# HGRN projections of heads 2 to 7 in pairs of units, seven block products for eight, with the orders of VectorE and ScalarE rearranged

## The chip, the core and the metric

The kernel runs on one core of one Trainium2 chip. The metric is the device time of one execution in microseconds, the median of three runs. Of the core's engines this text uses TensorE (PE; its weight loads are PEld), VectorE (DVE), ScalarE (ACT), GpSimd (POOL) and SyncE (SP), which here only issues transfers. PSUM is the memory that TensorE writes its sums to; it has eight banks of 128x512 float32.

## What is computed

Two transformer blocks in a row on 1024 tokens of width 1024, all in float32. The change is inside the first block's mixer, in its input projection:

```
def _hgrn2_mixer(h, w_in, lower_bound, out_norm, w_out):
    proj = h @ w_in
    q, f, i, g = jnp.split(proj, 4, axis=-1)
    log_f = jnp.logaddexp(jnp.log(lb), jnp.log1p(-lb) + jax.nn.log_sigmoid(ff))
    k = (1.0 - lb) * jax.nn.sigmoid(-ff)
    qf = jax.nn.silu(q.astype(jnp.float32)) * (HGRN_HEAD_DIM ** -0.5)
    o = _hgrn2_chunk_scan(heads(qf), heads(k), heads(i.astype(jnp.float32)), heads(log_f))
    o = o * lax.rsqrt(jnp.mean(o * o, axis=-1, keepdims=True) + NORM_EPS)
    o = o.reshape(b, s, D_MODEL) * out_norm.astype(jnp.float32) * jax.nn.silu(g.astype(jnp.float32))
    return o.astype(h.dtype) @ w_out
```

There are 8 heads of width 128. Before it stands an RMS norm, behind it the residual, an MLP with squared ReLU, and then a second block of the same kind with a convolution and a retention mixer.

## The kernel before

**Products in three parts.** Every float32 factor is split into a high and a low part; a product is high*high + low*high + high*low, so one 128x128 weight block times 512 tokens is three matmuls (L955 to L957). Activations are kept transposed, 8 tiles of 128 features by 1024 tokens. A *unit* is one 128-wide column block of a weight matrix, 8 weight tiles. A unit times one half of the tokens is 8*3 = 24 matmuls of 128x512; a unit is 48. GpSimd makes the parts of each unit's weights (`split_unit`), SyncE loads the raw ones.

**The HGRN stage.** Units 3n, 3n+1, 3n+2 are value, forget (key) and query of head n. TensorE runs iterations n = 0 to 9 (`hgrn_iteration`): in iteration n it projects head n and does the scan's small matmuls of the two heads before it, the *newer* n-1 and the *older* n-2. The scan of a head is a chain of *side steps*, each a group of 128x128 matmuls into one of two PSUM pairs (side_ps), taken in turn; a step may start when VectorE or ScalarE has taken what stood in its pair two steps before. In order they are: L0 to L6 (levels of the intra-chunk scores, newer head), L7 (last level, older head), and of the older head v (turn the values), k (turn the keys), kv (chunk states), o (outputs), back (turn the outputs back). `HG_ORDER` has the order in an iteration: v, L7, L0, k, L1, kv, L2, L3, o, L4, L5, L6, back.

**What a level needs.** Level m+1 on TensorE needs level m to have gone through two engines: when TensorE has finished L m, VectorE multiplies keys and queries by the decays (`grow`, L1931, 1024 elements a row) and writes the scores (L1953), ScalarE gathers the next operand in two ACTIVATEs (L2896, L2897), then TensorE may start. L0 of a head needs its query done: projected, scaled by the inverse norm (L1979), sigmoid (ACT L2942), multiplied by it (L1989, `second(4)` and `second(5)`, one for each half of the tokens).

**Where the steps stand.** `mids[j]` is called in the middle of product j (there are six in an iteration, three units by two halves) and `ends[j]` behind it. So TensorE's queue is: 12 matmuls, a side step, 12 matmuls, a side step, and so on. The order of each engine is written out by hand and static; heads 4 to 7 run in a loop of two iterations.

**The pairing that block 2 already has.** From unit 6 of its input projection on, block 2 takes two units together (`paired`). The upper half of the contraction (4 of 8 feature tiles) is done by one level of Winograd's form of Strassen's method: seven products (`seventh`, 2 feature tiles, 6 matmuls each) in place of eight. The other 4 tiles are plain (`plain`, 12 matmuls). The seven are P1 (A11 B11), P5 (S1 T1), P2 (A12 B21), P6 (S2 T2), P3 (S4 B22), P7 (S3 T3), P4 (A22 T4): S are sums of weight blocks, made by GpSimd, T sums of activation blocks, made once. Four PSUM banks, called u, v, w, z, take them; ScalarE copies partial sums out (in_copy, L3388, to `in_c`), VectorE adds them up (L1787, L1797), and TensorE waits for the copies (`copied`) before it writes on. `then("P2")` and the like are the places between products where side steps can stand.

The profile's lines that matter are L955 to L957 (plain products), L1008, L1014, L1096 (side steps), L1931, L1953, L1921 and L1941 (levels on VectorE), L2016 and L2020 (chunk states), L1989 (query times sigmoid), L2896 and L2897 (gathers), L2908 (value taken from PSUM), L706 and L710 (weight parts on GpSimd), L1787, L1797, L3388 (the pairs' sums in block 2).

## Time and profile before

| | |
|---|---|
| median of three runs | 2268.04 us (2267.93 to 2269.16) |
| profiled execution's own time | 2269.89 us |
| its span, first to last instruction | 2268.1 us |
| granted TensorE clock, mean | 0.999 |
| PE busy | 2255.4 us, 99% |
| DVE busy | 1639.1 us, 72% |
| ACT busy | 898.2 us, 40% |
| POOL busy | 1202.4 us, 53% |

The profile is of one execution. A busy engine is one that executes an instruction; matmuls overlap, so a matmul's length (0.39 us for 128x512) is not its share of TensorE's time, which is the distance to the next start. Times in the rows are microseconds from the start of the span. The HGRN stage's iterations 2 to 7, which the change is about, run from 85.7 to 376.9 us.

### The profile page before, as it was taken

The page shows a single profiled execution, that of the slowest core. Times are in us where ns is not written, and L with a number is a line of the kernel's source. Part 1 is how long each engine was busy: PE and PEld are TensorE (multiplying, and loading weights), DVE is VectorE, ACT ScalarE, POOL GpSimd, SP SyncE. Part 2 cuts the span into 40 slices and gives each one's busy share as a digit, 9 for nine tenths or more (in the row PEclk, how much of TensorE's full clock was granted, in tenths as well). Part 3 has the DMA queues.
Part 4 walks back from the last instruction along what each step waited for, and adds up shares of the span by engine and source line. Part 5 has one row for each costly group of instructions (what it writes and reads, how often), then busy time and mean ns, then how long its engine had stood idle before and what let it go on. Part 6 is the DMA issues. An engine that isn't in the chain of part 4 may idle for free.

```text
span 2268.1 us, 32503 instructions
## 1 busy us (share of the span) xinstructions
PE 2255.4 (99%) x10798; PEld 1886.9 (83%) x10798; DVE 1639.1 (72%) x2304; ACT 898.2 (40%) x1467; POOL 1202.4 (53%) x1357
## 2 busy tenths in 40 slices
PE   9999999999999999999999999999999999999998
PEld 7888888888888888888888888888888888888887
DVE  7666666856778778776666777666787787787766
ACT  5233333324535434443432224322453454344433
POOL 4332323234566566656546665764556665666562
PEclk9999999999999999999999999999999999999999
DMA  4101110124264555455313211112335545554553
GB/s 158 38 29 38 29 37 28 38 75 148 93 210 147 181 185 200 140 195 187 112 56 113 73 38 38 56 56 93 130 131 186 208 143 185 185 190 146 198 197 140
DMA packets 59722, 273.82 MB, mean 121 GB/s; under 512 B 7152, under 2 KB 10352, under 8 KB 41712
## 3 DMA queue, kind: packets, MB, share of 16 engines
q1 hardware_dynamic: 58512, 269.99, 34.8%
q10 hardware_dynamic: 1120, 2.65, 0.3%
q8 instruction: 54, 0.88, 0.2%
q14 instruction: 36, 0.29, 0.0%
HBM read 210.75 MB, written 61.87 MB: 120 GB/s over the span
## 4 chain that ended last, share of the span: by engine, by line
PE 93%; DVE 3%; DVEq 1%; POOL 1%; ACT 1%; DMA 1%; issue 0%; SPq 0%; POOLq 0%; ACTq 0%
PE prod_ps L955 10%; PE prod_ps L957 10%; PE prod_ps L956 10%; PE prod_ps L1221 8%; PE prod_ps L1223 8%; PE prod_ps L1222 8%; PE side_ps L1221 7%; PE side_ps L1223 7%; PE side_ps L1222 7%; PE side_ps L1096 2%; PE side_ps L1008 2%; PE prod_ps L1647 2%; PE prod_ps L1649 2%; PE prod_ps L1648 2%; PE prod_ps L1635 2%; PE prod_ps L1637 2%
## 5 line engine op out<-in xcount | busy, mean ns | idle before, releaser
L955 PE MATMUL prod_ps<-operand_hi,w_hi 128*128 128x512 f32 x984 | 393.0, 399 | 2.5 <-DVE operand_lo L1824 1.6
L957 PE MATMUL prod_ps<-operand_hi,w_lo 128*128 128x512 f32 x984 | 384.5, 391 | 0.0
L956 PE MATMUL prod_ps<-operand_lo,w_hi 128*128 128x512 f32 x984 | 383.5, 390 | 0.0
L706 POOL CAST w_hi<-w_raw 128x1024 fp32r<-128x1024 f32 x59 | 64.8, 1099 | 467.0 <-PE prod_ps L957 409.4
L751 POOL TENSOR_TENSOR w_lo<-w_raw,w_hi 128x256 fp32r<-128x256 f32 x168 | 155.4, 944 | 128.3 <-ACT w_hi L3045 127.6
L710 POOL TENSOR_TENSOR w_lo<-w_raw,w_hi 128x256 fp32r<-128x256 f32 x236 | 216.7, 948 | 4.7
L955 PEld LDWEIGHTS prod_ps<-operand_hi,w_hi 128*128 128x128 f32 x984 | 185.1, 188 | 39.8 <-DVE operand_lo L1824 2.1
L957 PEld LDWEIGHTS prod_ps<-operand_hi,w_lo 128*128 128x128 f32 x984 | 184.8, 188 | 40.1
L956 PEld LDWEIGHTS prod_ps<-operand_lo,w_hi 128*128 128x128 f32 x984 | 185.2, 188 | 35.7
L751 POOL TENSOR_TENSOR w_lo<-w_s,w_hi 128x256 fp32r<-128x256 f32 x168 | 129.1, 772 | 141.9 <-ACT w_more_hi L3053 116.5
L2256 DVE TENSOR_TENSOR x_res<-prod_ps,x_res 128x512 f32<-128x512 f32 x130 | 89.0, 684 | 95.0 <-PE prod_ps L1223 95.0
L3045 ACT ACTIVATE w_hi<-w_raw 128x512 fp32r<-128x512 f32 x114 | 71.1, 628 | 190.4 <-PE side_ps L1223 78.7
L2256 DVE TENSOR_TENSOR x_res<-side_ps,x_res 128x512 f32<-128x512 f32 x182 | 122.4, 683 | 27.4 <-PE side_ps L1223 23.3
L3049 ACT ACTIVATE w_hi<-w_s 128x512 fp32r<-128x512 f32 x114 | 72.0, 631 | 162.6 <-DVE w_s L2140 162.6
L751 POOL TENSOR_TENSOR w_s_lo<-w_s,w_more_hi 128x256 fp32r<-128x256 f32 x168 | 123.8, 758 | 0.0
L2241 DVE TENSOR_TENSOR wino_lo<-wino,wino_hi 128x1024 fp32r<-128x1024 f32 x78 | 110.5, 1429 | 11.4 <-ACT wino_hi L3116 9.3
L3053 ACT ACTIVATE w_more_hi<-w_s 128x512 fp32r<-128x512 f32 x114 | 71.9, 633 | 86.7 <-DVE w_s L2150 86.7
L1931 DVE TENSOR_TENSOR hgrn_kq<-hgrn_kq,hgrn_decay 128x1024 f32<-128x1024 f32 x48 | 59.3, 1235 | 50.8 <-PE side_ps L1096 49.1
L2896 ACT ACTIVATE hgrn_mixed<-hgrn_kq 128x256 f32<-128x256 f32 x56 | 23.8, 425 | 170.3 <-DVE hgrn_kq L1931 126.1
L751 POOL TENSOR_TENSOR w_a_lo<-w_raw,w_more_hi 128x256 fp32r<-128x256 f32 x84 | 69.4, 826 | 37.3 <-ACT w_more_hi L3056 37.3
L2140 DVE TENSOR_TENSOR w_s<-w_s,w_raw 128x256 f32<-128x256 f32 x114 | 78.2, 686 | 8.5
L3116 ACT ACTIVATE wino_hi<-wino 128x1024 fp32r<-128x1024 f32 x78 | 80.9, 1055 | 4.6 <-DVE wino L2245 2.9
(450 smaller groups left out, 6336.8 us busy)
## 6 DMA issues: line engine op xcount, KB each, us to landing
w_raw<-stream SPq DMA_DIRECT2D x202, 512.0 KB, 3.7
x_park<-x_res SPq DMA_DIRECT2D x45, 1024.0 KB, 8.3
x_res<-x_park SPq DMA_DIRECT2D x45, 1024.0 KB, 6.8
swapped<-op_park SPq DMA_DIRECT2D x39, 1024.0 KB, 5.1
op_park<-swapped SPq DMA_DIRECT2D x6, 1024.0 KB, 7.9
x_in<-x_t SPq DMA_DIRECT2D x16, 256.0 KB, 5.6
x_res<-x_t SPq DMA_DIRECT2D x8, 512.0 KB, 4.6
end_park<-x_res SPq DMA_DIRECT2D x4, 1024.0 KB, 4.3
```

The costliest lines, as they stand in the source:

```text
L710: low = nc.gpsimd.tensor_tensor(w_lo[:, slot, ks], w_raw[:, slot, ks], w_hi[:, slot, ks].bitcast(F32), ALU.subtract)
L751: return nc.gpsimd.tensor_tensor(dst, src, high.bitcast(F32), ALU.subtract)
L955: nc.tensor.matmul(into, w_h, a_h, start=(k == 0), stop=False)
L956: nc.tensor.matmul(into, w_h, a_l, start=False, stop=False)
L957: last = nc.tensor.matmul(into, w_l, a_h, start=False, stop=(k == KT - 1))
L1221: nc.tensor.matmul(into, w_h, a_h, start=first and kk == 0, stop=False, skip_group_check=not first)
L1222: nc.tensor.matmul(into, w_h, a_l, start=False, stop=False, skip_group_check=not first)
L1223: mm = nc.tensor.matmul(into, w_l, a_h, start=False, stop=kk == 1, skip_group_check=not first)
L2140: nc.vector.tensor_tensor(made[:, 2:4], made[:, 0:2], raw[:, 0:2], ALU.subtract).then_inc(w_sum, 1)
L2241: nc.vector.tensor_tensor(op_lo[op][:], src, op_hi[op][:].bitcast(F32), ALU.subtract).then_inc(s_ready, 1)
L2256: nc.vector.tensor_tensor(x_res[:, m, tokens(half)], src, x_res[:, m, tokens(half)], ALU.add).then_inc(down_taken, 1)
L3116: nc.scalar.activation(op_hi[op][:], src, ACT.Copy).then_inc(s_high, 1)
```

## The change

**Units in pairs.** The 18 units of heads 2 to 7 become 9 pairs and run through `paired`, which now takes its semaphores and tiles from a record (`PairedStage`), one for block 2 (`in2`) and a new one for the HGRN stage (`in1`). Each pair is 7*6 + 4*12 = 90 matmuls where two units were 96. The loop over heads 4 to 7 is written out. For each pair ScalarE gets 4 copies from PSUM (L3122) and 4 ACTIVATEs that make high parts of the weights and their sums (L3145, L3151, L3157, L3159), VectorE gets 3 additions with PSUM (L1930) and one without (L1917). GpSimd makes the sums of weights and their low parts (`split_paired`) in place of `split_unit`.

**T operands.** T1 to T4 are made in iteration 1: on VectorE 8 SCALAR_TENSOR_TENSORs of 128x512 (L2290) and 4 low parts of 128x1024 (L2297), on ScalarE 4 scalings of 128x512 and 4 high parts of 128x1024. x_in lies in another order of tiles, so that those that they need are not written over. T4 lies where the operand of feature tiles 0 and 1, second half, was. Those are loaded again (2 transfers of 256 KB on SP's queue, before the load of unit U_G1+2) and split again at the end of iteration 7; TensorE waits for them (`b12_back`) at the second product of iteration 8.

**Orders.** In TensorE's queue the side steps move to the places between the products of a pair, three pairs for two heads. For odd heads the turn of the values and L7 now stand behind the second product (`ends`), no longer in the middle of the first one. On VectorE the key is no longer scaled by (1-lb)*128^-0.5; the factor 128^-0.5 (1-lb) goes to the query, so `second` is now two SCALAR_TENSOR_TENSORs of 128x256 (L2143) for one TENSOR_TENSOR of 128x512, and the TENSOR_SCALAR of 128x1024 (L2064) goes. L6 of even iterations writes the scores before `grow`.

```diff
+            def two_heads(n):
+
+                steps = [hgrn_steps(n + k, k) for k in range(2)]
+                mids, ends = steps[0][0] + steps[1][0], steps[0][1] + steps[1][1]
+                for p in range(3):
+                    m0, m1, m2, m3 = mids[4 * p:4 * p + 4]
+                    e0, e1, e2, e3 = ends[4 * p:4 * p + 4]
+                    paired(in1, (3 * n - U_PAIRED1) // 2 + p,
+                           {"P2": m0, "c11": e0, "P6": m1, "c12": e1, "P7": m2, "c22": e2, "P4": m3, "c21": e3})
...
+                elif n % 2 == 0:
+                    mids = [turn_v_and_last_level, turn_k, chunk_kv, None, lambda: newer_level(4), lambda: newer_level(5)]
+                    ends = [lambda: newer_level(0), lambda: newer_level(1), lambda: newer_level(2), third_level_then_out,
+                            None, sixth_level_then_back]
+                else:
+                    mids = [None, lambda: newer_level(0), kv_then_second_level, lambda: newer_level(3), None, None]
+                    ends = [turn_v_and_last_level, keys_then_first_level, None, out_then_fourth_level,
+                            lambda: newer_level(5), sixth_level_then_back]
...
-            for n in range(1, 4):
-                hgrn_iteration(n, n % 2)
-            with pe.Fori(2, HEADS1 // 2) as i:
-                hgrn_iteration(i * 2, 0, i=i)
-                hgrn_iteration(i * 2 + 1, 1, i=i)
+            hgrn_iteration(1, 1)
+            for n in range(2, HEADS1, 2):
+                two_heads(n)
...
+                if 2 <= n < HEADS1:
+                    level(par, LEVELS - 1)
+                    group(0)
+                    newer_level(0)
+                    if par:
+                        group(1)
+                        newer_level(1)
+                    else:
+                        first_pair_of(u)
+                        newer_level(1)
+                        group(1)
+                    states()
+                    newer_level(2)
+                    group(2)
+                    newer_level(3)
+                    if par:
+                        first_pair_of(u + 1)
+                    group(3)
+                    finish_keys()
+                    newer_level(4)
+                    norm_factor(n - 1)
+                    group(4)
+                    newer_level(5)
+                    normed(n)
+                    if not par:
+                        first_pair_of(u + 2)
+                    newer_level(6)
+                    second(4)
+                    if n == HEADS1 - 1:
+                        low_12()
+                    group(5)
+                    second(5)
+                    return
...
+            def odd_iteration(n, j):
+                take_v(n)
+                q_sigmoid(n - 1, 1)
+                in_high_more(in1, j)
+                newer_gather(n, 1)
+                take_k(n)
+                copy_p1(in1, j)
```

With these lists TensorE's queue for an even head n and head n+1 is, a number being a run of projection matmuls: first pair 18, v L7, 12, L0, 6, k, 18, L1, 6, kv, 12, L2, 18, L3 o; second pair 18, L4, 18, L5, 18, L6 back, 18, v' L7', 6, L0', 12, k' L1'; third pair 18, kv' L2', 18, L3', 18, o' L4', 18, L5', 18, L6' back'. A stroke marks iteration n+1, whose newer head is n.

The first place where the prediction looks is VectorE's order around the query of head 2, whose tile is hgrn_kq_78 (head 1's is hgrn_kq_79), from the end of iteration 2 to L0 of head 2. Before:

```order
L1989 TENSOR_TENSOR hgrn_kq_78<-hgrn_kq_78,sig 128x2x2x128 [waits q_sig]
L1979 TENSOR_TENSOR hgrn_kq_78<-prod_ps,inv_rms 128x2x2x128 [waits prod]
L1989 TENSOR_TENSOR hgrn_kq_78<-hgrn_kq_78,sig 128x2x2x128 [waits q_sig]
L1931 TENSOR_TENSOR hgrn_kq_79<-hgrn_kq_79,hgrn_decay_88 128x2x8x64 [waits side_done]
L1932 TENSOR_TENSOR hgrn_decay_89<-hgrn_decay_88 128x8
L1953 COPY_PREDICATED hgrn_scores_81<-masks,side_ps 128x4x64 x2
L1921 TENSOR_TENSOR hgrn_kq_78<-hgrn_kq_78,hgrn_f 128x4x2x128 [waits side_done]
L1941 TENSOR_TENSOR hgrn_scores_80<-side_ps,ident 128x1024
L1811 TENSOR_TENSOR hgrn_v_t_77<-prod_ps,inv_rms 128x512 [waits prod]
```

The same stretch in the changed kernel:

```order
L1930 TENSOR_TENSOR in_c_215<-prod_ps,in_c_215 128x512 [waits in1_prod]
L2131 TENSOR_TENSOR hgrn_kq_78<-in_c_215,inv_rms 128x2x2x128
L2143 SCALAR_TENSOR_TENSOR hgrn_kq_78<-hgrn_kq_78,lb,sig 128x2x128 [waits q_sig]
L2143 SCALAR_TENSOR_TENSOR hgrn_kq_78<-hgrn_kq_78,lb,sig 128x2x128
L2076 TENSOR_TENSOR hgrn_kq_79<-hgrn_kq_79,hgrn_decay_88 128x2x8x64 [waits side_done]
L2077 TENSOR_TENSOR hgrn_decay_89<-hgrn_decay_88 128x8
L2100 COPY_PREDICATED hgrn_scores_81<-masks,side_ps 128x4x64 x2
L1930 TENSOR_TENSOR in_c_216<-prod_ps,in_c_216 128x512 [waits in1_prod,in1_copied]
L1954 TENSOR_TENSOR hgrn_v_t_77<-in_c_216,inv_rms 128x512
L2066 TENSOR_TENSOR hgrn_kq_78<-hgrn_kq_78,hgrn_f 128x4x2x128 [waits side_done]
L2088 TENSOR_TENSOR hgrn_scores_80<-side_ps,ident 128x1024
```

The value group of the next head (an addition and a scaling) now stands ahead of L0's `grow` (L2066), where before it stood behind L0's scores, and the query's scaling has an addition ahead of it.

The second place is ScalarE's order at the same time: from the gather for L7 to the gather for L1 of head 2. L2927 takes the outputs back, L2908 takes the turned values, L2942 is the sigmoid of the query. Before:

```order
L2896 ACTIVATE hgrn_mixed<-hgrn_kq_79 128x4x64 [waits level_fed]
L2897 ACTIVATE hgrn_mixed<-hgrn_kq_79 128x4x64
L2927 ACTIVATE hgrn_o<-side_ps 128x1024 [waits side_done]
L2942 ACTIVATE sig<-hgrn_kq_78 128x512 [waits evac]
L2908 ACTIVATE hgrn_v<-side_ps 128x1024 [waits side_done]
L2896 ACTIVATE hgrn_mixed<-hgrn_kq_78 128x256 [waits level_fed]
L2897 ACTIVATE hgrn_mixed<-hgrn_kq_78 128x256
```

In the changed kernel (L3181 takes the values, L3207 is the sigmoid):

```order
L3199 ACTIVATE hgrn_o<-side_ps 128x1024 [waits side_done]
L3169 ACTIVATE hgrn_mixed<-hgrn_kq_79 128x4x64 [waits level_fed]
L3170 ACTIVATE hgrn_mixed<-hgrn_kq_79 128x4x64
L3122 ACTIVATE in_c_216<-prod_ps 128x512 [waits in1_used,in1_prod]
L3181 ACTIVATE hgrn_v<-side_ps 128x1024 [waits side_done]
L3207 ACTIVATE sig<-hgrn_kq_78 128x512 [waits in1_used]
L3157 ACTIVATE in_more_hi<-in_s_211 128x512 [waits in1_sum]
L3159 ACTIVATE in_more_hi<-w_raw 128x256 [waits prod]
L3169 ACTIVATE hgrn_mixed<-hgrn_kq_78 128x256 [waits level_fed]
```

The sigmoid of the query's second half now stands behind the turned values, and those behind a copy of a partial sum.

## Rows read from the trace of the kernel before

**Rows 1.** The page, part 1: busy us, share of the span, instructions.

```profile
PE 2255.4 (99%) x10798; PEld 1886.9 (83%) x10798; DVE 1639.1 (72%) x2304; ACT 898.2 (40%) x1467; POOL 1202.4 (53%) x1357
```

**Rows 2.** TensorE's waits from 0 to 700 us: total, times, longest.

```profile
PE prod_ps L955 <- DVE operand_lo L1824: 1.6, 1, 1.6
```

**Rows 3.** Busy time by stretch, two iterations: stretch, its us, each engine's busy.

```profile
191.72:240.25 48.53, 48.53 (x286) 42.39 (x285) 32.34 (x51) 16.34 (x28) 13.39 (x15) 1.00 0.12 33
240.25:288.78 48.53, 48.53 (x286) 42.39 (x285) 32.38 (x51) 16.33 (x28) 13.39 (x15) 1.00 0.11 33
```

**Rows 4.** TensorE's timeline: start, us, engine, line, operation, count.

```profile
246.59 1.07 PE L1096 MATMUL side_ps<-hgrn_kq,hgrn_mixed 128*128 128x128 f32 x8
247.41 0.48 PE L955 MATMUL prod_ps<-operand_hi,w_hi 128*128 128x512 f32 x1
...
250.26 1.72 PE L1008 MATMUL side_ps<-hgrn_v,hgrn_k_t 128*128 128x128 f32 x14
...
252.65 0.48 PE L955 MATMUL prod_ps<-operand_hi,w_hi 128*128 128x512 f32 x1
...
258.22 1.05 PE L1096 MATMUL side_ps<-hgrn_kq,hgrn_mixed 128*128 128x128 f32 x8
```

**Rows 5.** VectorE's timeline of one iteration: start, us; in brackets its idle time before.

```profile
234.53 1.23 DVE L1989 TENSOR_TENSOR hgrn_kq<-hgrn_kq,sig 128x512 f32<-128x512 f32 x1 [0.70 <-ACT sig L2942]
235.98 1.22 DVE L1931 TENSOR_TENSOR hgrn_kq<-hgrn_kq,hgrn_decay 128x1024 f32<-128x1024 f32 x1 [0.23 <-PE side_ps L1096]
...
237.36 0.78 DVE L1953 COPY_PREDICATED hgrn_scores<-masks,side_ps 128x256 f32<-128x256 uint8 x2
240.53 1.23 DVE L1921 TENSOR_TENSOR hgrn_kq<-hgrn_kq,hgrn_f 128x1024 f32<-128x1024 f32 x1 [2.40 <-PE side_ps L1008]
241.67 1.22 DVE L1941 TENSOR_TENSOR hgrn_scores<-side_ps,ident 128x1024 f32<-128x1024 f32 x1
...
247.70 1.34 DVE L1931 TENSOR_TENSOR hgrn_kq<-hgrn_kq,hgrn_f 128x1024 f32<-128x1024 f32 x1 [3.90 <-PE side_ps L1096]
...
252.36 0.28 DVE L2016 COPY hgrn_state<-side_ps 128x128 f32<-128x128 f32 x1
...
255.37 1.23 DVE L1931 TENSOR_TENSOR hgrn_kq<-hgrn_kq,hgrn_decay 128x1024 f32<-128x1024 f32 x1 [0.21 <-issue]
```

**Rows 6.** ScalarE's timeline at a gather and at the value's turn.

```profile
230.90 0.42 ACT L2896 ACTIVATE hgrn_mixed<-hgrn_kq 128x256 f32<-128x256 f32 x1 [2.80 <-DVE hgrn_kq L1931]
231.22 0.40 ACT L2897 ACTIVATE hgrn_mixed<-hgrn_kq 128x256 f32<-128x256 f32 x1
...
233.87 0.63 ACT L2942 ACTIVATE sig<-hgrn_kq 128x512 f32<-128x512 f32 x1 [1.29 <-DVE hgrn_kq L1979]
235.09 1.02 ACT L2908 ACTIVATE hgrn_v<-side_ps 128x1024 f32<-128x1024 f32 x1 [0.59 <-PE side_ps L1014]
```

**Rows 7.** TensorE's timeline: the value's turn and L0.

```profile
234.01 1.04 PE L1014 MATMUL side_ps<-ident,hgrn_v_t 128*128 128x128 f32 x8
...
238.55 1.95 PE L1008 MATMUL side_ps<-hgrn_kq 128*128 128x128 f32 x16
```

**Rows 8.** Block 2's paired stage, one stretch of a pair, columns as in rows 3.

```profile
1333.00:1357.00 24.00, 24.00 (x133) 20.68 (x132) 20.09 (x28) 6.26 (x10) 13.13 (x14) 1.00 0.15 44
```

**Rows 9.** Block 2's pair sums, tile in_c: duration ns min/median/max, first and last start.

```profile
L1787 DVE TENSOR_TENSOR in_c<-prod_ps,in_c x33: 676/691/693, 1293.3 to 1545.4; 128x512 f32<-128x512 f32 x33
...
L1797 DVE TENSOR_TENSOR in_c<-in_c,in_c x11: 640/1092/1229, 1302.6 to 1535.8; 128x512 f32<-128x512 f32 x11
```

**Rows 10.** Lines L1931, L1989 and L1874: duration ns min/median/max.

```profile
L1931 DVE TENSOR_TENSOR hgrn_kq<-hgrn_kq,hgrn_decay x48: 1215/1226/1635, 64.0 to 431.1; 128x1024 f32<-128x1024 f32 x48
L1989 DVE TENSOR_TENSOR hgrn_kq<-hgrn_kq,sig x16: 691/1227/1258, 47.1 to 380.1; 128x512 f32<-128x512 f32 x16
L1874 DVE SCALAR_TENSOR_TENSOR g_in<-g_in,gain,sig x10: 732/748/1521, 403.9 to 458.2; 128x512 f32<-128x512 f32 x10
```

**Rows 11.** GpSimd's timeline beside rows 5.

```profile
231.94 3.27 POOL L710 TENSOR_TENSOR w_lo<-w_raw,w_hi 128x256 fp32r<-128x256 f32 x4
```

More of the change, by code:

```diff
@@ L31 @@
 from contextlib import ExitStack
+from dataclasses import dataclass
 import numpy as np
@@ L2072, in hgrn_iteration, with in1_combine @@
                 second(5)
-                third(5)
+                if n == 1:
+                    in1_low(T4, 4)
+            def in1_combine(op, m, half, other):
+                if op == T1:
+                    dve.wait_ge(in1.scaled, 2)
+                for kk in range(2):
+                    last = nc.vector.scalar_tensor_tensor(
+                        in1.raw[op][:, kk], x_in[:, x_in_at[m + kk], tokens(half)], gain[:, G_MIX1, m + kk:m + kk + 1],
+                        in1.raw[other][:, kk], ALU.mult, ALU.subtract)
+                last.then_inc(in1.t_made, 1)
@@ L2973, in _, with q_sigmoid @@
-            for n in range(4):
-                hgrn_iteration(n, n % 2)
-            with act.Fori(2, HEADS1 // 2) as i:
-                hgrn_iteration(i * 2, 0, i=i)
-                hgrn_iteration(i * 2 + 1, 1, i=i)
+            def q_sigmoid(n, part):
+                q, par = 3 * n + 2, n % 2
+                half = halves_of(q)[part]
+                act.wait_ge(*written(q, half))
+                nc.scalar.activation(by_chunk(sig[:, half]), h_part(par, True, half), ACT.Sigmoid).then_inc(q_sig, 1)
@@ new lines, in f_sigmoids, with newer_gather, in1_high @@
+            def f_sigmoids(n, part):
+                unit, par = 3 * n + 1, n % 2
+                half = halves_of(unit)[part]
+                act.wait_ge(*written(unit, half))
+                f = h_part(par, False, half)
+                nc.scalar.activation(by_chunk(h_d[0][:, tokens(half)]), f, ACT.Sigmoid)
+                nc.scalar.activation(f, f, ACT.Sigmoid, scale=-1.0).then_inc(gates, 1)
+            def newer_gather(n, number):
+                gather((n - 1) % 2, n - 1, number)
+            def in1_high(op, made):
+                act.wait_ge(in1.t_made, made)
+                nc.scalar.activation(in1.hi[op][:], in1.raw[op][:], ACT.Copy).then_inc(in1.t_high, 1)
@@ new lines, in high_12, with first_iteration @@
+            def high_12():
+                act.wait_ge(x_12_back, 32)
+                act.wait_ge(prod, 2 * U_G1 - 2)
+                for m in range(2):
+                    nc.scalar.activation(hi[0][:, m, HALF:S], x_12[:, m], ACT.Copy, scale=gain[:, G_MIX1, m:m + 1]
+                                         ).then_inc(high_12_back, 1)
+            def first_iteration():
+                for part in range(NH):
+                    f_sigmoids(0, part)
+                for part in range(NH):
+                    q_sigmoid(0, part)
@@ L3709, in mlp_units, with pair_columns @@
         return units + [unit(w2, groups * WINO_K, m * P) for m in range(KT)]
-    blocks = [unit(*block) for block in blocks]
+    def pair_columns(blocks, first, end):
+        for n in range(first, end, 2):
+            columns = np.concatenate([w[:, col:col + P] for w, _, col in blocks[n:n + 2]], axis=1)
+            blocks[n:n + 2] = [pair_unit(columns, 0, 0), upper_unit(columns, X_WINO * P, 0)]
+        return [unit(*block) if isinstance(block, tuple) else block for block in blocks]
+    blocks = pair_columns(blocks, U_PAIRED1, U_G1)
     blocks += mlp_units(a["mlp_w1"][0], a["mlp_w2"][0], 0)
```

900 lines of the change are left out of this document (543 added, 357 removed).

## The prediction

> **What bounds the kernel now.** I read the page's busy shares first: PE 99%, DVE 72%, POOL 53%, ACT 40% [rows 1]. Then TensorE's waits over the first 700 us: they add up to a few microseconds, the longest 1.6 at the very start [rows 2]. Then the stretch of one iteration of the HGRN stage: 48.53 us, all of them busy on TensorE, with DVE at 32.3, ACT at 16.3 and POOL at 13.4 [rows 3]. So TensorE sets the pace, and 6 iterations of this are what the change touches. Busy alone does not say that TensorE is fed, so the timeline was read for distances from start to start: 12 projection matmuls between two side steps take 2.85 us (247.41 to 250.26), 24 take 5.57 (252.65 to 258.22) [rows 4]. A matmul is then 2.72/12 = 0.227 us, and each run costs 0.13 more for the change of kind. 144 matmuls in ten runs are 34.0 us, the side steps 14.5: sum 48.5, the whole iteration. There is no hidden idle time, and every matmul removed is worth 0.227 us, if what stands behind it is ready that much earlier.
>
> That is the question. A side step stands at a fixed place in TensorE's queue, and the engines that feed it have delays of their own. VectorE starts 0.04 us after TensorE's last matmul of a level ends (246.59 + 1.07 = 247.66, start 247.70) [rows 4, 5], a gather is 0.72 from its first start to its last end (230.90 to 231.62) [rows 6]. Level 2 to level 3: states and grow of L2 end at 255.37 + 1.23 = 256.60, gather to 257.4, and L3 starts at 258.22 [rows 4, 5]. So the slack of this chain is 0.8 us with 24 matmuls (5.57 us) between L2 and L3. The change puts 18 there.
>
> **What the change takes away.** 9 pairs lose 6 matmuls each: 54 * 0.227 = 12.3 us. In the new queue two heads have 18 runs (12 of 18, 3 of 12, 3 of 6 matmuls: 270) where two iterations had 20: 2 * 0.13 for each two heads, 0.8 in all. Together 4.3 us for two heads and 13.0 us for six. Side steps are the same in number.
>
> **What it adds beside TensorE.** On VectorE three additions from PSUM of 0.69 and one within SBUF of 0.64 to 1.23 for a pair [rows 9]: 3.2 us, 4.8 for a head; the key's scaling of 128x1024 (some 0.7) goes, the query's becomes two pieces. 32.3 + 4.6 = 37 of some 46.4 us, 80%. ScalarE gets 8 ACTIVATEs for a pair, about 0.6 each, on 16.3: no bound. GpSimd had 13.1 us for a pair in block 2 [rows 8] against 13.4 for an iteration before [rows 3], that is 39 for two heads in place of 27. Block 2 runs a whole pair in about 24 us with TensorE busy throughout [rows 8]; here a pair has 31. So the weights' parts are in time, and the four copies too: they cost nothing on the path. What they take is VectorE's slack.
>
> Wherever a duration is not shown in the trace, the bounds are these. The query's piece of 128x256 (SCALAR_TENSOR_TENSOR): the 128x512 one takes 0.73 to 1.52 [rows 10], so between 0.37 and 0.75 each alone and up to 1.5 beside GpSimd; I take 0.45. A scaling that now reads in_c in SBUF: 0.69 to 1.26, from L1989, which has the same size and two SBUF inputs [rows 10]; I take 0.75. L1931 takes 1.22, at worst 1.64 [rows 10].
>
> **The chains, walked through one pair of heads.** With runs of 6, 12 and 18 at 1.49, 2.85 and 4.21 and the side steps as they are, the period is 92.8 us. Time 0 is the first matmul of the first pair, and TensorE is taken not to stall before.
>
> *Chain A, to L0'.* v' starts at 52.7. ScalarE takes it 1.08 after (234.01 to 235.09) [rows 6, 7], 1.0 long, and only then comes the sigmoid, 0.63: 55.4. VectorE's two pieces: 0.9, 1.5 beside GpSimd. E = 56.3 to 56.9. L0' has its place at 55.8: late by 0.5 to 1.0. Before, this product ended at 235.76 and L0 started at 238.55 [rows 5, 7]. Putting v' later is what makes the sigmoid late, as ScalarE's order has it behind.
>
> *Chain B, L0' to L1'.* After E VectorE does L7' (235.98 to 238.14 and a drain: 2.4), the addition 0.79, the scaling 0.65 to 1.1, and then grow and scores of L0', 2.36 (240.53 to 242.89) [rows 5]; L1' uses the same PSUM pair as L0', so it also needs the scores taken. With 0.2 for drains and 0.05 to TensorE: E + 6.4 to E + 6.9. TensorE is there 5.2 after L0' starts (1.70 for L0', which is its 1.95 [rows 7] less the overlap of 0.25, then 2.85 and 0.7): A and B together make L1' late by 1.6 to 2.8, I take 2.1.
>
> *Chain C, kv' to L3'.* From the end of kv': 0.2, states 3.0 (252.36 to 255.37), grow 1.23 [rows 5], 0.03, gather 0.72 to 0.76, 0.05: 5.3. TensorE needs 0.82 + 4.21 = 5.03. Late by 0.3, firm, as no GpSimd work is due then.
>
> *Chain D, L1 to L3 in the even iteration.* L1's end + 4.05 (247.70 to 251.75, where the next starts), addition and scaling 1.4 to 1.9, states 3.0, grow 1.23, gather 0.8: at 28.4 to 29.1 against a place at 28.5, and the outputs behind it wait for L2's scores. 0 to 0.7, I take 0.3.
>
> *Chain E, L4 to back.* VectorE goes from L4 through the norm's sums, group 4 and L5 to `normed` without a pause in either iteration; my sums end 0.3 before the place or up to 0.9 behind in each. 0 to 1.5 for both, I take 0.4.
>
> Sum 3.1 us for two heads (1.9 to 5.3), 9.3 for six (5.7 to 16). Each first pair starts anew, for its L0 has 4 us to spare, so nothing adds up.
>
> **Once each.** Iteration 1: VectorE gets 8 pieces of 0.75 and four low parts of 1.2, 11 us. It idled there, as there is no older head, but L6, the second query half and three low parts end at about 95.1, and L0 of head 1 has its place at 94.3: 0.8 (0 to 2). The seam into iteration 8: splitting the reloaded tiles puts two pieces of 128x512 ahead of head 7's query: 0.3 (0 to 1). The reload itself is issued at P5 of the last pair, some 25 us before it is used, for 5.6 us: hidden.
>
> **The sum.** -13.0 + 9.3 + 0.8 + 0.3 = -2.6 us on the execution profiled, 2269.89 to 2267.3. That execution is 1.85 above the median of the runs, so 2268.04 - 2.6 = 2265.4 us.
>
> A row on contention, and a rule. L1989 takes 0.69 alone and 1.23 to 1.26 mostly [rows 10], and the slow ones stand beside GpSimd's work: at 234.53 GpSimd is still at its low parts (231.94 for 3.27) [rows 5, 11]. In my sum that is a surcharge on a few instructions. The Trainium skill, page "SBUF — State Buffer", section "SBUF: two separate sides", has it that VectorE with two SBUF inputs and GpSimd hold a shared port pair as an exclusive lock for the whole instruction, and the other fully blocks. The trace agrees in size: 0.54 more is most of one GpSimd piece. By this rule each such instruction that starts while GpSimd works waits for the rest of its piece, and GpSimd's busy time grows by half here; that is the third case below.
>
> **The rivals.**
>
> *Nearly the whole gain.* The chains are shorter than I made them: a few tenths each, and A falls away if the query's pieces cost under 0.4 and the sigmoid starts earlier. For it: block 2 shows the same machinery without a wait. Against it: block 2 has no chain of levels, and C needs no contention. The loss would be 0.8 for two heads and 0.5 at the start: -13.0 + 2.4 + 0.5 = -10.1, 2257.9. With half of my chains it is 2262.
>
> *Slower: GpSimd's work lies on VectorE's chain of levels.* Each grow, scaling and query piece between L4 and L1' (some 10 with two SBUF inputs) waits for a GpSimd piece at 0.54, 5.4 for two heads on top of 3.1, as VectorE has no pause there. From 5.5 us for two heads on it decides (3 * 5.5 = 16.5 against 13.0 + 4.5 - 1.1). It gives -13.0 + 25.5 + 1.1 = +13.6; with half of the waits, +5.5, 2273.5. For it: GpSimd 39 us for 27, VectorE at 80%. Against it: half of GpSimd's pieces fall into VectorE's waits for L1 and kv.
>
> *The gain is used up at the start.* A T operand comes late (P5 of the first pair has its place at 87.1, its low part is done at 86.1 to 87.0) and the head behind it with it: 3 us more, -2.6 + 3 = +0.4, 2268.4. Not doing what it says (fewer matmuls) I hold excluded: 90 are written out for a pair.
>
> **The numbers.** My forecast 0.45, nearly the whole gain 0.25, slower 0.15, used up at the start 0.15. A measurement of this kernel can tell about 0.2%, 4.5 us, from no change. Faster by more is under 2263.5: the second case and the lower quarter of mine, 0.37. Slower is over 2272.6: the third case, 0.14. The same 0.49. The range that holds 8 in 10 goes into both cases: 2258 to 2273; mine alone is 2262 to 2269.
>
> **What the changed profile would show.** Chain A and B: TensorE waiting at L1102 for the query product (L2143) in three places by 0.5 to 1.0, and at L1189 for the gather or the scores of L0' by 1 to 2. Chain C: L1189 waiting for L3169/L3170 by 0.3. One period of two heads (from L0 to L0 two iterations later) of 95.9 us; at 93 the second case is right, at 98.3 and more the third. TensorE's run of 18 matmuls at 4.21 would show the unit price right. L2143 at more than 0.75 each or L2076 at more than 1.3 in the mean would show that contention is larger than I have it. What would make me wrong above all: an earlier E.

## The result, and the profile after

The changed kernel takes 2276.8 us (median of 6 runs, 2275.0 to 2280.1); the kernel before, in the same series, 2268.2 (6 runs). The ratio is 1.0039, with a 95% interval of 1.0026 to 1.0051: 8.6 us slower, where 2.6 us faster was forecast and 2273.0 was the upper end of the range.

The page of the changed kernel, part 1, in the columns of [rows 1]:

```profile
PE 2247.2 (99%) x10744; PEld 1877.9 (83%) x10744; DVE 1694.0 (75%) x2363; ACT 939.2 (41%) x1549; POOL 1266.4 (56%) x1420
```

The 54 matmuls are gone, and TensorE is busy for 8.2 us less, but the span of this execution is 2273.3 us, 5.2 more than before. So TensorE now stands still. Its waits from 0 to 700 us say where. The kernel before had 1.6 [rows 2] and 1.5 us at the very start, which are here too, and nothing else over 0.5:

```profile
PE side_ps L1189 <- DVE hgrn_scores L2088: 4.6, 3, 1.6
PE side_ps L1102 <- ACT hgrn_v L3181: 3.0, 1, 3.0
PE side_ps L1102 <- DVE hgrn_kq L2143: 1.9, 3, 0.6
PE side_ps L1189 <- ACT hgrn_mixed L3170: 1.9, 2, 1.4
PE side_ps L1108 <- DVE o_keep L2045: 1.6, 4, 0.4
...
PE prod_ps L1049 <- POOL w_lo L801: 1.2, 1, 1.2
```

TensorE's timeline has them one by one (in brackets the idle time before and what ended it). First the start, then one period of two heads, and last the seam, where the unpaired units follow the last pair:

```profile
79.35 1.16 PE L1189 MATMUL side_ps<-hgrn_kq,hgrn_mixed 128*128 128x128 f32 x8 [1.41 <-ACT hgrn_mixed L3170]
...
98.44 2.02 PE L1102 MATMUL side_ps<-hgrn_kq 128*128 128x128 f32 x16 [2.95 <-ACT hgrn_v L3181]
...
235.97 1.09 PE L1108 MATMUL side_ps<-ident,o_keep 128*128 128x128 f32 x8 [0.42 <-DVE o_keep L2045]
...
244.96 2.05 PE L1102 MATMUL side_ps<-hgrn_kq 128*128 128x128 f32 x16 [0.64 <-DVE hgrn_kq L2143]
...
252.09 1.15 PE L1189 MATMUL side_ps<-hgrn_kq,hgrn_mixed 128*128 128x128 f32 x8 [1.56 <-DVE hgrn_scores L2088]
...
383.13 0.50 PE L1049 MATMUL prod_ps<-operand_hi,w_hi 128*128 128x512 f32 x1 [1.16 <-POOL w_lo L801]
```

They are L5 of head 0 in iteration 1 and L0 of head 1 in iteration 2; the back turn of an even iteration, L0 and L1 of an odd one; and the first product of unit U_G1 behind the last pair. One period of two heads, from L0 to L0 two iterations later, in the columns of [rows 3], whose two iterations make 97.06 us:

```profile
196.05:293.08 97.03, 94.40 (x549) 81.43 (x548) 79.12 (x116) 43.90 (x80) 47.62 (x51) 1.00 0.11 33
```

The pairs save 4.3 us here, which would make 92.8, and 4.2 are lost again. The account of the whole stage, from L0 of head 0 (50.96 before, 50.44 after) to L0 of iteration 8 (384.15 and 390.53), against the queue without waits:

| term | predicted | in the trace |
|---|---|---|
| fewer matmuls and runs | -13.0 | -13.0 |
| levels, three periods | +9.3 (3.1 each) | +12.6 (4.2 each) |
| iterations 1 and 2: L5 1.6, L0 3.1, L3 0.5 more than in other periods | +0.8 | +5.2 |
| seam into iteration 8 (in the third period, which has 6 matmuls fewer) | +0.3 | +1.8 |
| sum | -2.6 | +6.6 (the starts give +6.9) |

The first two rows of the last column are worked out: -13.0 from the counts of matmuls and runs at the trace's 0.227 and 0.13 us, and 4.2 as what 97.03 has over the 92.8 that the queue's parts add up to.

Ahead of L0 of head 0 0.5 us and behind L0 of iteration 8 1.2 are won in this execution, and no run shows why. So the two profiled executions differ by 5.2 us, the medians by 8.6: the changed kernel's is the fastest of its six, and the one before lies 1.7 above its median. The 6.9 of this stage lie within the interval of the runs, which is 5.9 to 11.6 us.

### The profile page after: what moved, and what is told of

It is laid out like the page before. It is cut to its first block, busy times and chain, and to the rows that moved or that the text cites. A ratio compares the mean times of both kernels' runs of the same rounds, so it can differ in the third digit from the quotient of the medians.

```text
span 2273.3 us, 32450 instructions
## 1 busy us (share of the span) xinstructions
PE 2247.2 (99%) x10744; PEld 1877.9 (83%) x10744; DVE 1694.0 (75%) x2363; ACT 939.2 (41%) x1549; POOL 1266.4 (56%) x1420
## 4 chain that ended last, share of the span: by engine, by line
PE 91%; DVE 5%; DVEq 2%; ACT 1%; issue 1%; POOL 0%; DMA 0%; SPq 0%; POOLq 0%; ACTq 0%
PE prod_ps L1463 8%; PE prod_ps L1464 8%; PE prod_ps L1465 8%; PE side_ps L1463 7%; PE side_ps L1464 7%; PE side_ps L1465 7%; PE prod_ps L1049 7%; PE prod_ps L1051 7%; PE prod_ps L1050 7%; PE prod_ps L1340 3%; PE prod_ps L1342 2%; PE prod_ps L1341 2%; PE prod_ps L1330 2%; PE prod_ps L1328 2%; PE prod_ps L1329 2%; PE side_ps L1189 2%
## 5 line engine op out<-in xcount | busy, mean ns | idle before, releaser
L1049 PE MATMUL prod_ps<-operand_hi,w_hi 128*128 128x512 f32 x696 | 275.3, 395 | 3.2 <-POOL w_lo L801 1.6
L1051 PE MATMUL prod_ps<-operand_hi,w_lo 128*128 128x512 f32 x696 | 271.9, 391 | 0.0
L1050 PE MATMUL prod_ps<-operand_lo,w_hi 128*128 128x512 f32 x696 | 271.7, 390 | 0.0
L842 POOL TENSOR_TENSOR w_lo<-w_raw,w_hi 128x256 fp32r<-128x256 f32 x168 | 155.7, 947 | 127.7 <-ACT w_hi L3400 127.3
L797 POOL CAST w_hi<-w_raw 128x1024 fp32r<-128x1024 f32 x41 | 44.5, 1086 | 269.0 <-PE prod_ps L1051 175.6
L801 POOL TENSOR_TENSOR w_lo<-w_raw,w_hi 128x256 fp32r<-128x256 f32 x164 | 156.7, 987 | 3.3
L1049 PEld LDWEIGHTS prod_ps<-operand_hi,w_hi 128*128 128x128 f32 x696 | 131.2, 188 | 30.8 <-POOL w_lo L801 2.2
L1051 PEld LDWEIGHTS prod_ps<-operand_hi,w_lo 128*128 128x128 f32 x696 | 131.1, 188 | 27.9
L1050 PEld LDWEIGHTS prod_ps<-operand_lo,w_hi 128*128 128x128 f32 x696 | 131.1, 188 | 26.2
L1340 PE MATMUL prod_ps<-operand_hi,w_hi 128*128 128x512 f32 x320 | 127.9, 400 | 0.0
L1342 PE MATMUL prod_ps<-operand_hi,w_lo 128*128 128x512 f32 x320 | 125.2, 391 | 0.0
L1341 PE MATMUL prod_ps<-operand_lo,w_hi 128*128 128x512 f32 x320 | 124.7, 390 | 0.0
```

Source lines behind the costliest of these rows:

```text
L801: low = nc.gpsimd.tensor_tensor(w_lo[:, slot, ks], w_raw[:, slot, ks], w_hi[:, slot, ks].bitcast(F32), ALU.subtract)
L842: return nc.gpsimd.tensor_tensor(dst, src, high.bitcast(F32), ALU.subtract)
L1049: nc.tensor.matmul(into, w_h, a_h, start=(k == 0), stop=False)
L1050: nc.tensor.matmul(into, w_h, a_l, start=False, stop=False)
L1051: last = nc.tensor.matmul(into, w_l, a_h, start=False, stop=(k == KT - 1))
L1340: nc.tensor.matmul(into, w_h, a_h, start=first, stop=False, skip_group_check=not start)
```

## The experiments

All times are medians; the kernel before ran beside each series, at 2268.7 to 2269.0 us. Kernels are compared with the changed one at 2276.8, run again at 2276.6. "Period" is the distance from L0 of iteration 3 to L0 of iteration 5, 97.01 in the changed kernel.

### Iteration 1 in another order

```diff
+                newer_gather(1, 5)
                 f_sigmoids(1, 1)
                 in1_high(T3, 2)
-                newer_gather(1, 5)
...
+                copy_p1(in1, 0)
+                copy_p5(in1, 0)
+                take_v(2)
                 q_sigmoid(1, 1)
...
-                    in1_low(T2, 3)
                 group(5)
-                    in1_low(T3, 3)
                 second(5)
+                    in1_low(T2, 3)
+                    in1_low(T3, 3)
```

> The changed kernel with iteration 1 in another order only. ScalarE: the gather for L5 of head 0 ahead of the sigmoids of head 1's key; the first pair's two copies and the turned values ahead of the sigmoid of head 1's second query half. VectorE: the second query half of head 1 before the low parts of T2, T3 and T4. Theory 1 (a feeding engine is late because of what its order has in front): TensorE's waits of 1.5 us for L5 and 3.0 us for L0 of head 1 go; L0 of head 1 starts at about 94.3 us in place of 98.4, the time falls by 4, from 2276.8 to 2272.8 us. Theory 2 (VectorE is slowed by GpSimd, and its work of 11 us more in iteration 1 has no room in any order): the waits only move behind L0, to the products with T2 and T3, and the time falls by less than 1 us.

2275.75 us, -1.0, which lies within the spread of the runs. L5 no longer waits, and L0 of head 1 comes 43.2 us after L0 of head 0 in place of 48.0. But TensorE then stops at the key turn behind it:

```profile
PE side_ps L1108 <- DVE hgrn_scores L2100: 3.9, 1, 3.9
```

VectorE had the low parts of T2, T3 and T4 in a row ahead of L7. The second theory holds for this order, though the wait moved to the key turn and not to the products with T2 and T3: the time is VectorE's and moves with it.

### One value half behind L0's scores

```diff
                     level(par, LEVELS - 1)
-                    group(0)
+                    if not par:
+                        group(0)
                     newer_level(0)
                     if par:
+                        group(0)
                         group(1)
```

> The changed kernel with one place moved in VectorE's order: in odd iterations the first value half of the next head (an addition and a scaling, 1.5 us) stands behind L0's grow and scores, no longer ahead of them. Theory 1 (order): the wait of 1.8 us at L1 of the odd iterations falls to 0.3 to 0.5, three times, and nothing else comes late: -4, 2272.8 us. Theory 2 (VectorE has no pause there because of GpSimd): the 1.5 us are only put off, the next level or the chunk states come late instead, and the time falls by less than 1 us.

2271.88 us, -4.9. The period is 95.60, and the waits for hgrn_scores (4.6 us, three times) are gone from the list with nothing in their place. Order alone costs 1.4 of the 4.2 us.

### Fewer columns on GpSimd

```diff
+                few = slice(0, 8 if s is in1 and j else P)
...
-                low(w_lo[:, 0, 0:2], raw[:, 0:2], w_hi[:, 0, 0:2], 1).then_inc(s.parts, 1)
+                low(w_lo[:, 0, 0:2, few], raw[:, 0:2, few], w_hi[:, 0, 0:2, few], 1).then_inc(s.parts, 1)
```

> The changed kernel; in pairs 2 to 9 of the HGRN stage GpSimd computes only the first 8 of 128 columns in 9 of its 15 instructions of a pair (the low parts of the first weights, both casts and all four low parts of the plain half, the low part of A22), with every wait and signal kept. So those low and high parts are left out of the computation. It takes away about half of GpSimd's busy time there. Theory 1 (order, with contention as a surcharge): VectorE's instructions with two SBUF inputs between L4 and L1 of the odd iteration (L2076 at 1.57 to 1.80, L2045 at 1.58, a pair of L2143 at 1.70) lose about half of their 3.3 us of surcharge, TensorE's waits fall by 0.7 to 1.2 us for two heads, the time by about 3, to 2274 us; L1 of odd iterations still waits 1 us or more. Theory 2 (contention is the cause of all these waits): they go, 4 us for two heads, and the time falls by 9 to 12, to 2266 us or less.

2271.35 us, -5.4, between the 3 and the 9 to 12 of the two theories. Its period, to be held against the one of the changed kernel:

```profile
148.17:243.62 95.45, 93.61 (x549) 81.38 (x549) 72.67 (x116) 44.14 (x81) 32.52 (x52) 1.00 0.11 34
```

GpSimd is busy for 15.1 us less, a third of its 47.6 and not the half that was expected, and VectorE, whose instructions are the same, for 6.4 less. That is contention (two engines slowing each other) in plain numbers. TensorE gains only 1.6 of it. At the head of the chain VectorE now idles (its row, then ScalarE's two at the same place):

```profile
242.68 0.88 DVE L2144 SCALAR_TENSOR_TENSOR hgrn_kq<-hgrn_kq,lb,sig 128x256 f32<-128x256 f32 x2 [1.63 <-ACT sig L3208]
```

```profile
241.11 1.03 ACT L3182 ACTIVATE hgrn_v<-side_ps 128x1024 f32<-128x1024 f32 x1 [2.21 <-PE side_ps L1109]
242.03 0.62 ACT L3208 ACTIVATE sig<-hgrn_kq 128x512 f32<-128x512 f32 x1
```

The turned values are at 241.11 and the sigmoid behind them at 242.03: the prediction's chain A, which is real but second in line. With VectorE quick, ScalarE's order is what holds L0. L1 of the odd iterations waits 1.5 as before. A third of GpSimd's work is worth 1.6 of the 4.2 us; what the other two thirds cost was not tried.

### The seam

```diff
-            split_units(U_G1, U_OUT1 + 2)
+            split_unit(U_G1, 0, (in1.prod, 7 * (IN1_PAIRS - 1) + 4))
+            split_unit(U_G1 + 1, 1)
+            split_units(U_G1 + 2, U_OUT1 + 2)
```

> The changed kernel, but GpSimd may split the first unit after the last pair (unit U_G1) as soon as the last pair's product with S2 is done, and doesn't wait for the product with A22. Theory 1 (order): GpSimd starts on it before 376.9 us, its 6 us are over before TensorE needs them at 381.7, and TensorE's wait of 1.2 to 1.4 us there goes: -1.3, 2275.5 us. Theory 2: the back turn or the reloaded tiles' low parts are late behind it and take the wait over: no change.

2274.54 us, -2.3. In the changed kernel GpSimd starts unit U_G1 when the product with A22 is done, and needs 6 us beside a busy VectorE:

```profile
377.05 1.17 POOL L797 CAST w_hi<-w_raw 128x1024 fp32r<-128x1024 f32 x1 [27.25 <-PE prod_ps L1330]
378.30 4.77 POOL L801 TENSOR_TENSOR w_lo<-w_raw,w_hi 128x256 fp32r<-128x256 f32 x4
```

It had idled for 27 us before that. With the early start the last period, L0 to L0, is 46.73 us for its second half in place of 48.55: 1.8 us, the whole seam, the last back turn's wait with it.

### The query early

```diff
                     if not par:
                         first_pair_of(u + 2)
+                        group(5)
                     newer_level(6)
                     second(4)
-                    group(5)
+                    if par:
+                        group(5)
                     second(5)
...
+                q_sigmoid(n, 1)
                 take_back(n)
...
-                q_sigmoid(n - 1, 1)
```

> The changed kernel, with the second half of the even heads' query (addition, scaling) ahead of L6 on VectorE, and its sigmoid ahead of the back turn and the last gather on ScalarE; before it they stood behind L6 and behind the turned values. Its product ends 7 us before VectorE takes it. Theory 1 (VectorE's order makes L0 of odd iterations late: it idles 0.70 us for the sigmoid): the idle time goes, the waits at L0 and L1 of the odd iterations fall together by 0.7 for two heads, -2.1, 2274.7 us from 2276.8. Theory 2 (L6's scores and gather are late behind it): L7 of the odd iteration waits in their place, no change.

2271.12 us, -5.7: more than twice the expected gain. The period is 95.42. L0 no longer waits, and the wait at L1 is 0.6 in place of 1.6:

```profile
PE side_ps L1189 <- DVE hgrn_scores L2088: 1.8, 3, 0.6
```

### The odd value turn back in the middle

```diff
-                    mids = [None, lambda: newer_level(0), kv_then_second_level, lambda: newer_level(3), None, None]
-                    ends = [turn_v_and_last_level, keys_then_first_level, None, out_then_fourth_level,
+                    mids = [turn_v_and_last_level, lambda: newer_level(0), kv_then_second_level, lambda: newer_level(3), None, None]
+                    ends = [None, keys_then_first_level, None, out_then_fourth_level,
```

> The changed kernel with the odd value turn and L7 back in the middle (behind the product S3 T3 of the second pair), 12 matmuls earlier in TensorE's queue. The prediction's chain A: the sigmoid of the query's second half is late because it stands behind the turned values on ScalarE; then the wait at L0 of odd iterations goes, -0.8 three times, 2274.5 us. Rival (from the trace of the changed kernel: the values are taken at 243.12 and the query is scaled at 243.33, so VectorE is as late as ScalarE): L0 stays late, and L7, whose gather ends at 240.1, now waits about 1 us at its new place at 239.1: +3, 2279.8 us.

2276.19 us, no change. The wait of 0.64 at L0 goes, as chain A had it, and L7 has one of 0.79 in its place, as the rival had it; neither theory had the sum:

```profile
240.44 1.16 PE L1189 MATMUL side_ps<-hgrn_kq,hgrn_mixed 128*128 128x128 f32 x8 [0.79 <-ACT hgrn_mixed L3170]
...
252.38 1.15 PE L1189 MATMUL side_ps<-hgrn_kq,hgrn_mixed 128*128 128x128 f32 x8 [1.36 <-DVE hgrn_scores L2088]
```

### All reorderings

The edits of iteration 1, the value half, the seam and the query together, with `in1_low(T3, 3)` behind L7 and `in1_low(T4, 4)` behind L0 in iteration 2, and the later back turn that is shown by itself below.

> All reorderings on the changed kernel: ScalarE's and VectorE's orders in iteration 1, with the low parts of T3 and T4 moved into iteration 2 behind L7 and L0 (before, with all of them ahead of L7, the wait of 3.0 at L0 had become one of 3.9 at the key turn); the value half behind L0's scores in odd iterations; the query's second half early; the back turn of even iterations 6 matmuls later; the early split of unit U_G1. Theory 1 (the levels and the start wait by order alone): 1.4 + 0.7 + 0.5 for two heads, 7.8 for six, 1.8 at the seam, 3 at the start, 12.6 in all from 2276.8: 2264.2 us, 4 below the kernel before. Theory 2 (VectorE is the bound from L4 to L1 of the odd iteration, with GpSimd's contention): the gains don't add, at least 1.5 us for two heads stays, 2268 or more.

2264.55 us, -12.2, and 4.4 below the kernel before (ratio 0.9980, interval 0.9970 to 0.9990). That is the first theory (2264.2). The period is 94.55, and a single listed wait of 0.5 is left in it. The other 1.2 us above 92.8 lie in places too short for the list, among them the runs of 18 before L3 (4.38 and 4.35 for 4.21) and L3 and L6 right before another side step (1.05 for 0.82); how much of that is waiting stays open. VectorE is as busy as in the changed kernel:

```profile
145.98:240.53 94.55, 94.04 (x550) 81.44 (x549) 78.71 (x117) 43.91 (x80) 47.43 (x52) 1.00 0.11 34
```

### The changed kernel again

> The changed kernel as it is, on the same chip as the three others: 2276.8 us; a base for their differences, and a second trace, to see which waits vary between executions (its runs lay between 2275.0 and 2280.1).

2276.62 us (2275.2 to 2278.3). This trace is 2.9 us longer than the first one, and the difference arises in two places only: 1.6 before L0 of head 0, and 1.2 between L0 of head 1 and L0 of head 2. The second is told in the last section; for the first no run shows a cause.

### The best of them

```diff
                 second(4)
                 group(5)
+                    in1_low(T2, 3)
                 second(5)
-                    in1_low(T2, 3)
...
-                    if not par:
+                    if not par and n > 2:
                         group(0)
                     newer_level(0)
                     if n == 2:
                         in1_low(T4, 4)
+                        group(0)
```

(against the kernel with all reorderings)

> As the kernel with all reorderings (2264.55 us), but in iteration 1 the low part of T2 fills VectorE's idle 0.70 us before the query's second product, and in iteration 2 the low part of T4 stands ahead of the first value half. In its predecessor's trace TensorE waited 0.8 at the key turn of iteration 2 (98), 0.7 at L1 (103), 1.0 at the product with T3 (105) and 0.65 at L3 (117). Theory 1 (order): 2 to 2.5 of these 3.2 us go, 2262.3 us. Theory 2 (VectorE is full in iterations 1 and 2 by the T operands, with 11 us more): the waits move to another step, no gain beyond 0.5.

2262.64 us (9 runs, 2262.3 to 2263.6), 6.1 below the kernel before (ratio 0.9974, interval 0.9964 to 0.9983) and 14.2 below the changed one. The waits at the key turn and at the product with T3 are gone, L1 waits 0.2; L3 in iteration 2 now has 1.2, the longest that is left in the stage.

### No T operands

```diff
-                for kk in range(2):
-                    last = nc.vector.scalar_tensor_tensor(
...
-                last.then_inc(in1.t_made, 1)
+                dve.sem_inc(in1.t_made, 1)
```

(and so for the low parts, the high parts and the scalings)

> The changed kernel with the making of T1 to T4 left out (8 combinations and 4 low parts on VectorE, 4 scalings and 4 high parts on ScalarE); TensorE's products read plain tiles in their place, so the output isn't the reference's. All waits and signals stay. Theory 1 (the start loses by VectorE's 11 us): the waits of 1.6 at L5, 3.1 at L0 of head 1 and 0.5 at L3 go: -5, 2271.6 us from 2276.6. Theory 2 (ScalarE's order loses it: the turned values stand behind a sigmoid and copies): L0 of head 1 still waits 1 to 2 us, -3, 2273.6 us.

2271.69 us, -5.1: the first theory to the tenth. L0 of head 1 starts at 94.36 without a wait, and from 60 to 135 us TensorE has one wait of 0.4.

### The query's product as before

```diff
-                        for o in range(2):
-                            last = nc.vector.scalar_tensor_tensor(q[:, :, o], q[:, :, o], lb[:, 2, n:n + 1],
...
+                        last = nc.vector.tensor_tensor(q, q, by_chunk(sig[:, half]), ALU.mult)
...
+                    nc.vector.tensor_scalar(h_part(par, False), h_part(par, False), lb[:, 4, at], float(P) ** -0.5,
```

> The changed kernel with the query times sigmoid again one TENSOR_TENSOR of 128x512 for each half, and the key scaled by its factors in one TENSOR_SCALAR of 128x1024 with the other key step, as in the kernel before. Theory 1 (two pieces of 128x256 are dearer on the chain to L0 and L1 of odd iterations: 1.70 and 0.88 against 1.23 and 0.69): -0.6 for two heads, -2, 2274.6 us. Theory 2 (the key's scaling, some 0.8, falls where VectorE has no pause either, between L3 and L5): as much is lost there, 2276 to 2278.

2276.73 us, and periods of 97.16 and 96.62: no change in the time. The waits at L0 of odd iterations go, those at L1 (4.7, three times) stay, and small ones come at other levels. This shows no difference in what the two forms cost the kernel.

### The back turn later

```diff
-                            None, sixth_level_then_back]
+                            None, lambda: newer_level(6)]
...
+                mids[6] = steps[0][2]
```

> The changed kernel with the back turn of even iterations behind the product with T3, 6 matmuls after L6, instead of right behind L6. The prediction's chain E made VectorE's work from L4 to the normed outputs up to 1.5 us late for two heads. Theory 1: the wait of 0.48 at the back turn goes and nothing takes it over, -1.5 for six heads, 2275.1 us. Theory 2: the wait at L0 of the odd iteration grows by as much, since VectorE, and not TensorE's place, sets it; no change.

2276.03 us, no change. The wait at the back turn has gone to L0, where TensorE's waits for the query product doubled from 1.9 to 3.6:

```profile
PE side_ps L1102 <- DVE hgrn_kq L2144: 3.6, 3, 1.2
```

So this wait of TensorE, on a chain that VectorE sets, was worth nothing by itself. In the kernel with all reorderings the same edit stands beside shorter chains; it wasn't tried without it there.

## Why the prediction was wrong, point by point

**What bounds the kernel, and the gain.** Right as far as is known: 0.227 us for each matmul, 4.3 us for two heads, and most of the trace's runs of 18 take the predicted 4.2. That the period without waits is 92.8 us is a sum; the shortest that any kernel here reached is 94.5. With the waits 97.03, nearly the whole gain was waited away.

**Iteration 1: the step that failed most.** The prediction put 11 us of T operands on VectorE, said "It idled there", and looked at one place, L0 of head 1, for 0.8 us. They cost 5.1 (the kernel without T operands). Two things were missed. VectorE's work was walked through at one end of the iteration only. And ScalarE's order ties the T operands to TensorE: the gather for L5 stands behind a sigmoid and the high part of T3, the turned values behind the sigmoid of the query that VectorE scales late. VectorE's rows there, without a pause up to L0:

```profile
90.97 1.56 DVE L2143 SCALAR_TENSOR_TENSOR hgrn_kq<-hgrn_kq,lb,sig 128x256 f32<-128x256 f32 x2
92.45 1.75 DVE L2297 TENSOR_TENSOR in_t_lo<-in_t,in_t_hi 128x1024 fp32r<-128x1024 f32 x1
94.12 0.68 DVE L2131 TENSOR_TENSOR hgrn_kq<-prod_ps,inv_rms 128x512 f32<-128x512 f32 x1
94.72 1.21 DVE L2297 TENSOR_TENSOR in_t_lo<-in_t,in_t_hi 128x1024 fp32r<-128x1024 f32 x1
95.86 0.87 DVE L2143 SCALAR_TENSOR_TENSOR hgrn_kq<-hgrn_kq,lb,sig 128x256 f32<-128x256 f32 x2
```

The query's product was ready at about 86.9 (its last matmul starts at 86.50); its scaling starts at 94.12, behind a low part that nobody needs yet. ScalarE's rows behind it:

```profile
94.83 0.63 ACT L3207 ACTIVATE sig<-hgrn_kq 128x512 f32<-128x512 f32 x1 [4.68 <-DVE hgrn_kq L2131]
95.37 1.04 ACT L3222 ACTIVATE operand_hi<-in_t 128x1024 fp32r<-128x1024 f32 x1
96.32 1.06 ACT L3122 ACTIVATE in_c<-prod_ps 128x512 f32<-128x512 f32 x2
97.27 1.02 ACT L3181 ACTIVATE hgrn_v<-side_ps 128x1024 f32<-128x1024 f32 x1
```

ScalarE stood idle for 4.7 us before them, and the turned values, done by TensorE since 91.7, are taken only at 97.27; L0 starts when they are. The rival "the gain is used up at the start" had 3 us there from a late T operand, and a chance of 0.15: right in place, short in size, and by another mechanism.

**The seam.** Predicted 0.3 from VectorE's two pieces for the reloaded tiles; it cost 1.8, by GpSimd's late start above all. A plain unit frees its weights a whole product before they are needed again. After the last pair, the event that GpSimd waits for leaves 12 matmuls, L6 and the back turn. That wait was not among the steps costed.

**Chains A and B.** 2.1 us was taken, 1.6 to 2.8 given; the trace has 0.75 and 1.7 at L0 and L1, with small ones 2.7. The size was within its range, and B's way of counting, with a value half ahead of L0's own work, is borne out by the value half behind L0: L1's wait goes. The mechanism of A was wrong. E was blamed on ScalarE's order; in the changed kernel VectorE scales the query only at 242.64, and ScalarE, done with the turned values, had idled for 0.24 us when that was over and the sigmoid started (243.36):

```profile
241.85 0.69 DVE L1930 TENSOR_TENSOR in_c<-prod_ps,in_c 128x512 f32<-128x512 f32 x1
242.64 0.69 DVE L2131 TENSOR_TENSOR hgrn_kq<-in_c,inv_rms 128x512 f32<-128x512 f32 x1
244.03 0.88 DVE L2143 SCALAR_TENSOR_TENSOR hgrn_kq<-hgrn_kq,lb,sig 128x256 f32<-128x256 f32 x2 [0.70 <-ACT sig L3207]
```

**Chains C and D.** 0.3 and 0.3 taken; the trace has about 0.3 and 0.4.

**Chain E.** 0.4 was taken of 0 to 1.5; it is 0.9. These are the instructions beside GpSimd: L2045 for the outputs, L2076 for grow.

```profile
230.99 1.76 DVE L2076 TENSOR_TENSOR hgrn_kq<-hgrn_kq,hgrn_decay 128x1024 f32<-128x1024 f32 x1
...
234.34 1.58 DVE L2045 TENSOR_TENSOR o_keep<-o_keep,tok_rms 128x1024 f32<-128x1024 f32 x1
235.84 1.09 DVE L1917 TENSOR_TENSOR in_c<-in_c,in_c 128x512 f32<-128x512 f32 x1
...
237.52 1.80 DVE L2076 TENSOR_TENSOR hgrn_kq<-hgrn_kq,hgrn_decay 128x1024 f32<-128x1024 f32 x1
...
240.08 1.70 DVE L2143 SCALAR_TENSOR_TENSOR hgrn_kq<-hgrn_kq,lb,sig 128x256 f32<-128x256 f32 x2
```

The rows above stand against the shortest of their kind (minimum, median and maximum in ns):

```profile
L2143 DVE SCALAR_TENSOR_TENSOR hgrn_kq<-hgrn_kq,lb,sig x32: 471/517/1262, 45.5 to 389.4; 128x256 f32<-128x256 f32 x32
...
L2076 DVE TENSOR_TENSOR hgrn_kq<-hgrn_kq,hgrn_decay x48: 1215/1226/1800, 63.4 to 437.5; 128x1024 f32<-128x1024 f32 x48
```

The bound of 1.64 taken from [rows 10] for `grow` was too low by 0.16, and the median hides the rest. The mean of L2076, last number before the second bar, from 147.95 to 341.98 us:

```profile
L2076 DVE TENSOR_TENSOR hgrn_kq<-hgrn_kq,hgrn_decay 128x1024 f32<-128x1024 f32 x24 | 35.1, 1463 | 3.6 <-PE side_ps L1189 2.7
```

It is 1.46 us, where the prediction had named more than 1.3 as the sign that contention is larger than it had it; in the kernel with fewer columns on GpSimd it is 1.31.

**The rivals.** "Slower: GpSimd's work lies on VectorE's chain of levels" had the sign. Its mechanism is shown by the kernel with fewer columns on GpSimd, its price is not: 1.6 us for two heads for a third of that work, and the whole loss is 4.2, not 8.5. GpSimd's own time was put too low: 39 us for two heads, where the trace has 47.6. The 24 us of [rows 8] that were taken for a pair hold 14 of GpSimd's instructions, and a pair here has 17. The rival's threshold of 5.5 us for two heads was not reached. The kernel is slower at 4.2, because the start and the seam took 7.0 where 1.1 had been set aside. The rule named beside that rival (the Trainium skill, "SBUF — State Buffer", section "SBUF: two separate sides") says that one of the two engines is blocked for the other's whole instruction. The traces agree in part: `grow` beside GpSimd takes 0.35 to 0.58 more, less than one GpSimd piece (3.27/4 = 0.82 [rows 11]), and VectorE's 6.4 us came back for 15.1 of GpSimd's.

**The numbers.** The gain of 13.0 stands as a sum; 10.4 was given back in the sum, 19.6 in the trace: 3.3 more in the levels, 4.4 in iterations 1 and 2, 1.5 at the seam. So the step that failed is the sum of what is given back: the cost of the T operands above all, then the levels, which lie within their 5.7 to 16, and the seam. The case of the late start stood at +0.4 with the forecast's chains; none put it together with chains above the middle of their range. One sum of the prediction is off: with half of the chains the case of nearly the whole gain comes to about 2260.8, not 2262.

## What to carry to other kernels

When work per step shrinks on the engine that bounds, every fixed place in its queue moves forward, so walk the feeding engines through the first and the last iteration too, instruction by instruction, with each engine's order: two thirds of what was missed here was paid once. Ask of each wait whether removing it moves the chain or only TensorE's next stop: the value turn, the back turn and the query's form each took a wait away and left the time as it was, while moving work that nobody was waiting for yet out of the way, with none removed, gained 14 us. Where costs add up from several chains, also price the case in which several of them come out above the middle together.
